# The normed rows of the mixer's chunks are transposed by DMA from SyncE instead of by TensorE and ScalarE

### What does this kernel compute?

```python
y, new_ssm = ssd_scan(xs, dt, a, b, c, state)               # chunks of 128 tokens
y = y + ssd_d[:, None] * xs
y = y.reshape(bsz, l, D_SSD) * silu(z)
yg = y.reshape(bsz, l, 2, 512)
yg = yg * rsqrt(mean(yg * yg, axis=-1, keepdims=True) + EPS)
y_ssd = yg.reshape(bsz, l, D_SSD) * ssd_norm_w
...
y_sc = g_b * causal_dwconv(g_c * h, state, sc_conv_w)
out = concatenate([y_ssd, y_sc], axis=-1) @ w_out
```

### What does the change do?

SyncE issues one DMA transpose a chunk from `yn` into the chunk's place in `x_tok`, once both halves of `yn` are written. TensorE's eight transposes and ScalarE's copy are gone, and so is their entry in the list of PSUM places. ScalarE's squares wait for the DMA's semaphore. SyncE's other work of the loop (scratch stores, loads of the output weights) is written out by rounds between the transposes; before, all stores came first and then all loads, each held by its own wait.

```diff
-        self.p_yT, self.a_yT = sem("p_yT"), sem("a_yT")
+        self.d_yT = sem("d_yT")
...
+WO_LOAD = {8: [0], 9: [1], 10: [2], 11: [3], 12: [4], 15: [5, 6], 16: [7]}
 WO_AT = {9: [0], 10: [1], 11: [2], 12: [3], 15: [4], 16: [5, 6], 17: [7]}
...
 def mixer_places():
-        if 0 <= p:
-            out.append(("yT", p))
...
 def sync_program(e, d, b, s):
+    for r in range(NCH + 1):
+        if r in ROWS_AT[0:2]:
+            scratch_x(ROWS_AT.index(r))
+        if r - 1 in ROWS_AT[0:2]:
+            scratch_dtx(ROWS_AT.index(r - 1))
+        if r - 1 == ROWS_AT[1]:
+            e.wait_ge(s.a_decs, 1)
+            e.dma_start(out=d.scr_dec, in_=b.dec_s[:]).then_inc(s.d_scr, 16)
+        if r == ROWS_AT[2]:
+            scratch_bc()
+        if r >= 1:
+            c = r - 1
+            e.wait_ge(s.a_yn, 2 * c + 2)
+            e.dma_start_transpose(out=b.x_tok[:, c, :].rearrange("p (k t) -> p k t", k=8), in_=b.yn[:]).then_inc(s.d_yT, 16)
+        for n in WO_LOAD.get(r, []):
+            out_weight_row(n)
...
     e.wait_ge(s.d_scr, 16 * 9)
+    e.wait_ge(s.d_yT, 16 * NCH)
     gate(e, s, 2)
...
 def tensor_program(...):
-    def to_features(c):
-        pv = place("yT", c)[:].bitcast(BF16)
-        e.wait_ge(s.a_yn, 2 * c + 2)
-        for j in range(8):
-            last = e.transpose(pv[:, j * 128:(j + 1) * 128], b.yn[:, j * 128:(j + 1) * 128], b.ident_b[:])
-        last.then_inc(s.p_yT, 1)
...
 def scalar_program(...):
     def squares(c):
         e.wait_ge(s.v_gated, c + 1)
         for g in range(2):
             if c >= 1:
-                e.wait_ge(s.p_yT, c)
+                e.wait_ge(s.d_yT, 16 * c)
                 e.wait_ge(s.l_rs2, 2 * (c - 1) + 1)
...
-    def to_features(c):
-        e.wait_ge(s.p_yT, c + 1)
-        act(b.x_tok[:, c, :], mixer_bank(ps, ("yT", c))[:].bitcast(BF16), AF.Copy, s.a_yT)
```

More of the change, by code:

```diff
@@ L461, in mixer_places @@
     for r, ks in enumerate(UNITS):
-        f, t, p = r, r - 1, r - 2
+        f, t = r, r - 1
         if f < NCH:
@@ L596, in sync_program, with scratch_x, scratch_dtx, scratch_bc @@
     e.wait_ge(s.d_p2sx, 16 * 4)
-    for q in range(2):
+    def scratch_x(q):
         e.wait_ge(s.a_sr, q + 1)
         e.dma_start(out=d.scr_xs[:, q * 512:(q + 1) * 512], in_=b.p2sx[:]).then_inc(s.d_scr, 16)
+    def scratch_dtx(q):
         e.wait_ge(s.v_dtx, q + 2)
         e.dma_start(out=d.scr_dtx[:, q * 512:(q + 1) * 512], in_=b.p2sx[:]).then_inc(s.d_scr, 16)
[L602 to L611, removed]
+    def scratch_bc():
+        e.wait_ge(s.a_sr, 3)
+        for g in range(2):
+            e.dma_start(out=d.scr_B[:, g * 512:(g + 1) * 512].rearrange("b (r n) -> b r n", r=4),
+                        in_=b.p2sx[:, g * 128:(g + 1) * 128].unsqueeze(1).to_broadcast([NS, 4, 128])).then_inc(s.d_scr, 16)
+            e.dma_start(out=d.scr_C[:, g * 512:(g + 1) * 512].rearrange("b (r n) -> b r n", r=4),
+                        in_=b.p2sx[:, 256 + g * 128:256 + (g + 1) * 128].unsqueeze(1).to_broadcast([NS, 4, 128])).then_inc(s.d_scr, 16)
+    def out_weight_row(n):
         k, stage = WO_ROWS[n], WO_STAGE[n]
@@ L621, in sync_program @@
         e.dma_start(out=b.wo_f[stage][:], in_=d.w_out_t[:, k, :]).then_inc(s.d_wof[stage], 16)
+    stage_free = {0: (s.p_st, NCH), 5: (s.p_seg, 2 * NCH), 7: (s.p_st, 2 * NCH)}
+    for r in range(NCH + 1):
[14 more added lines that the diff above has]
+            out_weight_row(n)
     e.wait_ge(s.a_fin, 1)
@@ L973, in tensor_program @@
     given_up = {"cb": (s.v_cbm, 1), "gc": (s.a_gc, 1), "h": (s.v_h, 1), "smp": (s.a_smp, 1), "gb": (s.v_gb, 1),
-                "yT": (s.a_yT, 1), "z": (s.a_zs, 1), "sr": (s.a_sr, 1), "zs": (s.a_us, 1), "y2": (s.v_y2, 1), "st": (s.v_hT, 1)}
+                "z": (s.a_zs, 1), "sr": (s.a_sr, 1), "zs": (s.a_us, 1), "y2": (s.v_y2, 1), "st": (s.v_hT, 1)}
     def place(what, n):
@@ L1105, in tensor_program @@
             segments(f, 1)
-        if 0 <= p:
-            to_features(p)
         if 0 <= t < NCH:
```

### What does the profiler show before the change?

One profiled execution on the slowest core, in us unless ns is written; L12 is line 12 of the kernel. 1 busy time (PEld: TensorE's weight loads), 2 busy tenths in 40 slices (PEclk: granted clock), 3 DMA queues, 4 the chain that ended last, 5 costly groups with the idle time before them and its releaser, 6 DMA issues.

```text
span 1157.6 us, 19115 instructions; the slowest of 8 cores (1151.3 to 1157.6 us)
## 1 busy us (share of the span) xinstructions
PE 1035.6 (89%) x6210; PEld 498.5 (43%) x6210; DVE 738.0 (64%) x881; ACT 605.1 (52%) x1116; POOL 180.2 (16%) x278
## 2 busy tenths in 40 slices
PE   3679968798887879799899889999999999999997
PEld 1345533343443434344344344444444444444443
DVE  3669996778696968664899555555555556322222
ACT  4649864665757666642667255555555555211111
POOL 3420100212212121210233211111111110000000
PEclk9789988989898989899999899999999999999999
DMA  8534400101112121166898523333333331233331
GB/s 233 149 55 75 66 2 2 29 2 30 20 32 46 38 46 20 46 119 197 279 322 295 152 67 60 58 59 60 58 56 56 56 55 28 98 111 109 115 116 46
DMA packets 38535, 100.28 MB, mean 87 GB/s; under 512 B 5959, under 2 KB 7991, under 8 KB 38407
## 3 DMA queue, kind: packets, MB, share of 16 engines
q1 hardware_dynamic: 22455, 68.09, 18.2%
q0 software_dynamic: 15984, 30.97, 16.5%
HBM read 103.47 MB, written 26.99 MB: 113 GB/s over the span
## 4 chain that ended last, share of the span: by engine, by line
PE 75%; DVE 7%; ACT 7%; issue 5%; DMA 3%; POOL 2%; SPq 0%; ACTq 0%; DVEq 0%; POOLq 0%
PE Fb L879 3%; PE Fa L879 3%; PE Fe L879 3%; PE Fd L879 3%; PE Fh L879 3%; PE Fc L879 3%; PE Ff L879 3%; PE Fg L879 3%; PE Rc L879 3%; PE Ra L879 3%; PE Rd L879 3%; PE Rb L879 2%; PE Fg L1267 2%; PE Fb L1267 2%; PE p4ba L1174 2%
## 5 line engine op out<-in xcount | busy, mean ns | idle before, releaser
L1671 DVE SCALAR_TENSOR_TENSOR p5acca<-p5rawa,c_cwf,p5acca 128x512 f32<-128x512 f32 x60 | 45.1, 752 | 44.4 <-ACT p5acca L1290 41.3
L1671 DVE SCALAR_TENSOR_TENSOR p5accc<-p5rawc,c_cwf,p5accc 128x512 f32<-128x512 f32 x58 | 43.6, 751 | 42.3 <-ACT p5accc L1290 38.9
L1671 DVE SCALAR_TENSOR_TENSOR p5accb<-p5rawb,c_cwf,p5accb 128x512 f32<-128x512 f32 x58 | 43.6, 751 | 40.7 <-ACT p5accb L1290 37.7
L1029 PE MATMUL SG<-Rhi,lst_b 128*128 128x512 bf16 x64 | 21.5, 421 | 36.0 <-ACT Mbb L1290 19.9
L1290 ACT ACT_TABLE_LOAD x35 | 44.9, 1283 | 16.6 <-DMA p1xa<-xp 6.5
L742 POOL TENSOR_SCALAR rs<-ss 128x2 f32<-128x2 f32 (+1 forms) x17 | 7.0, 414 | 278.8 <-ACT yn L1290 278.7
L1290 ACT ACTIVATE p6ja<-p6ya 128x1024 bf16<-128x1024 f32 (+1 forms) x9 | 9.5, 1056 | 72.2 <-DVE p6ya L1668 72.2
L1290 ACT ACTIVATE p6jb<-p6yb 128x1024 bf16<-128x1024 f32 x8 | 8.5, 1056 | 66.8 <-DVE p6yb L1668 66.8
L797 POOL TENSOR_TENSOR hT<-hT,dec_all 128x1024 f32<-128x1024 f32 x15 | 31.8, 2123 | 27.7 <-ACT hTb L1290 27.7
L1290 ACT ACTIVATE yn<-t 128x512 bf16<-128x512 f32 x32 | 19.8, 621 | 30.2 <-DVE t L1665 30.2
L1671 DVE SCALAR_TENSOR_TENSOR p2accc<-p2rawc,c_cwx,p2accc 128x2048 f32<-128x2048 f32 x12 | 28.2, 2348 | 9.9 <-ACT p2accc L1290 9.1
(11 more groups left out here) (770 smaller groups left out, 2747.2 us busy)
## 6 DMA issues: line engine op xcount, KB each, us to landing
wd<-w_down_t POOLq DMA_DIRECT2D x22, 256.0 KB, 5.4
ssm_s<-oba SPq DMA_DIRECT2D x8, 512.0 KB, 5.7
ssm_s<-obb SPq DMA_DIRECT2D x8, 512.0 KB, 5.3
y_p<-p6oa SPq DMA_DIRECT2D x8, 512.0 KB, 2.9
y_p<-p6ob SPq DMA_DIRECT2D x8, 512.0 KB, 2.9
wo_fa<-w_out_t SPq DMA_DIRECT2D x6, 512.0 KB, 3.8
p4xa<-xp SPq DMA_DIRECT2D x6, 512.0 KB, 6.4
x_d<-p4ya SPq DMA_DIRECT2D x6, 512.0 KB, 4.9
```

The lines of the kernel that those rows point to most:

```text
L1029: last = e.matmul(ps.SG[:, q * 512:(q + 1) * 512], lhsT=b.lst_b[:], rhs=b.Rhi[:, at:at + 512], start=True, stop=True)
L1671: e.scalar_tensor_tensor(out=out, in0=in0, scalar=scalar, in1=in1, op0=ALU.mult, op1=op1).then_inc(sem, 1)
```

### How fast was the old version?

| | before |
|---|---|
| time, median of 3 | 1157.71 us |
| span of the profiled execution (slowest core) | 1157.6 us |
| PE busy | 1035.6 us (89%) |
| DVE busy | 738.0 us (64%) |
| ACT busy | 605.1 us (52%) |
| POOL busy | 180.2 us (16%) |
| PE idle before the segment matmuls (line 1029) | 36.0 us, of it 19.9 ended by ACT `Mbb` |
| `wo_f` load, 512 KB, issue to landing | 3.8 us |
| DMA in the loop, mean | 37 GB/s |
| mean granted TensorE clock | 0.962 |

### Did it help?

The kernel needs nearly the same time, 0.37% less.

The changed kernel takes 1153.86 us (median) against 1157.71 us; the ratio is 0.9963, with a 95% interval of 0.9951 to 0.9975, so by the ratio 4.3 us (2.9 to 5.7 us) were gained. The profiled execution of the changed kernel took 1153.86 us, its slowest core 1152.7 us.

A forecast was written before the change was run, and what follows sets the result against it. The prediction took TensorE to bound two-unit rounds and a chain through VectorE, ScalarE and GpSimd every third, single-unit round; 8.8 + 3 - 1.3 = 10.5 us won gave 1147.2 us, range 1140 to 1157.

The forecast's parts named there:

- stand in the chain in both kinds of round: In the mixer's loop, eight transposes a chunk leave TensorE's queue and the chain of waits: 5.4 + 3.4 = 8.8 us won.
- four chunks at 0.85 us each: In the mixer's single-unit rounds, where the clock was low, removing TensorE's transposes was to win 3.4 us.
- waits for the z gates: ScalarE's dropped copy, just ahead of the z gates, was to win 3 of TensorE's 5.2 us waiting for two z banks.
- Other banks and a longer low clock: In the loop, tiles rotating over other PSUM banks and longer TensorE idling in single-unit rounds were to cost 1.3 us.
- stay hidden behind other work: The added DMA per chunk was to fit the 15.8 us between complete normed rows and the next squares.
- The way to a slower kernel that was feared: A transpose over 16 us delays the squares; at 20 us, 64 us more, about 1220 us; chance of slower 0.21.

### Why the direction was right and the size was not

The main cause of the small gain: in most rounds of the mixer's loop TensorE's queue was the limit only by a little, and close behind it ran a second chain that the change leaves as it was. That chain goes from the exponentials on ScalarE over VectorE's masking of the decays, the taps of the short convolution, two products and the state part to the gating, then over the norm's squares and scale and the cast of the state to the next exponentials, for which TensorE's segment matmuls (the sums of the decays in the bank `SG`) wait. Taking 16 x 0.45 us of TensorE and 16 x 1.01 us of ScalarE away shortened the loop (from TensorE's first scores to its transpose of the short convolution's state) by 5.1 us only, 349.1 to 344.0 us, and the kernel from 1157.71 to 1153.86 us. The forecast had 10.5 us. With one VectorE product of 1.22 us (`Rhi`, for the decays of the next chunk) moved from that chain to behind the gating in both kernels, the same change is worth 12.9 us of loop, 338.4 to 325.5 us. Cores of the two kernels with the same 18.0 us at the low clock show it, so it isn't the clock's. Between rounds with transposes the change is then worth 0.71 to 0.92 us in twelve of thirteen distances from segment matmul to segment matmul, against five of thirteen without the move.

Point by point:

- The transposes were said to stand in the chain in both kinds of round and so to be worth 8.8 us. This step failed. The rows of the chain were right, but a piece of the chain is worth its length only while no other chain is close behind. With the eight transposes put back on TensorE beside the DMA, the loop took 347.6 us against 344.0 us: with the order of banks that goes with them they cost 3.7 us, not 8.8. That is 5.1 us of the 5.4 us by which the forecast was too high. In one long round (two units of the short convolution) the distance from segment matmul to segment matmul fell from 19.30 to 18.98 us, and that from the segment matmul to VectorE's gating stayed at 9.99 and 9.98 us.
- Of the 8.8 us, 3.4 us were four chunks at 0.85 us each, where the clock was low. This part of the term was counted at about double value. In five short rounds (one unit) TensorE pauses for 5.2 to 5.8 us, the granted clock falls from 1.00 to 0.50 during the pause, and it stays low for 6.8 us in both kernels (38.5 us in the loop before and after). The transposes of five chunks lay there, not four. Without them, z matmuls fill the low stretch: their busy time rose from 64.75 to 66.67 us for the same 256 matmuls. A transpose taken out of a stretch of unchanged length saves what it takes at the full clock, 0.45 us. By this estimate, which no run tests alone, the four chunks were forecast 4 x 0.4 = 1.6 us too high; the rest of the 5.1 us is the second chain's.
- Of the waits for the z gates, 3 us were counted as won. The waits did fall, from 7.0 to 3.2 us, but the loop didn't get them: the waits for the exponentials grew by 2.1 us and those for the state sums by 0.8 us. All that the change did besides TensorE's part (ScalarE's copy, the order of SyncE's work, the DMA) comes to 1.4 us of loop. The forecast had 3 - 1.3 = 1.7 us for this; that they nearly agree is luck, since neither of the two terms came about as it was reasoned.
- Other banks and a longer low clock were to give 1.3 us back. The low clock did not get longer. The other order of banks was not tried alone; it did not keep the change from being worth 12.9 us with the VectorE product moved. What was given back went to the second chain, several times as much as was allowed for.
- The DMA transpose was to stay hidden behind other work. Right. It lands in 3.7 us in the median and 10.2 us at most, where about 15 us are free from issue to the next squares, which overwrite the rows (384.87 to 400.02 us in one round), and at least 4.6 us were always left, so no squares waited for it. With the DMA transposes left out altogether the kernel took 1153.53 us, the same as with them. The loop was 1.1 us shorter, at a place where one low-clock stretch lasted 3.4 us and not 6.8 us.
- The way to a slower kernel that was feared, a DMA transpose of over 16 us that holds up the squares, did not occur.

On the clock the Trainium skill, page "TensorE: Matmul & The Clock Gate", section "Part 1: The HAM clock gate (the "warmup" mystery)", lists two states of the clock, 1.2 GHz as the default and again after idling, and 2.4 GHz when busy. The traces of both kernels agree: inside the loop the granted clock is 0.50 for 6.8 us around the end of each of the five pauses of 5.2 to 5.8 us and 1.00 between them, and a slice with 0.63 or 0.77 mixes the two.

On the transpose the Trainium skill, page "DMA: Bandwidth & Descriptors", section "Latency and other measured facts", gives an effective 261 GB/s for a DMA transpose, measured on one kernel; an estimate from that page's figure is 1.0 us for the 262,144 bytes of a chunk. The trace has 3.7 us from issue to landing, which includes the fixed parts of a DMA, so it neither confirms nor contradicts the rate; the measured landing is what counts for the buffer.

### What carries over to other kernels?

Before a piece is counted as won because it stands in the chain of waits, look for the chain that runs beside it: measure from one fixed event of the round (here TensorE's segment matmul) to the last step of the other engines, and see whether anything on that way gets shorter. A removal is worth at most the distance to that second chain, and the better first move may be to shorten it: here moving one product of 1.22 us by a few places on VectorE gave 10.7 us of loop alone and 23.6 us together with the change. Work that ran at the low clock behind a pause is to be counted at its full-clock time if other matmuls stand behind it and the stretch stays as long; this is the estimate above, not a measurement.

### What did the runs show of the hardware?

- A DMA transpose of 128 x 1024 bf16 values from SBUF to SBUF, issued from SyncE, holds the issuing queue for 1.22 us, where a plain load of 512 KB in the loop holds it for 0.40 to 0.55 us. It lands after 3.7 us (3.1 to 10.2 us). It consists of 1056 packets of 248 bytes in the mean: queue 1 went from 22455 packets and 68.09 MB to 39351 and 72.29 MB with sixteen of them.
- The stretches of low clock behind TensorE's pauses inside the loop lasted 6.8 or 3.4 us, nothing in between. After a pause of 5.2 to 5.8 us it was 6.8 us in all five short rounds before and after the change; with the DMA transposes left out, it was 3.4 us in one of them. With the decay product moved the pauses were 3.5 us long, and what followed differed for the same pause: 3.4 us or none in most rounds, 6.8 us in the last short round of the kernel before with the move, and 6.8 us in all five on two of its cores.
- Those two cores show what some 20 us more at the low clock cost this loop. TensorE's clock was at the low level for 41.4 and 41.5 us of it, against 18.0 to 21.4 us on the other six cores of the same execution, and their loop was 2.9 us longer (341.3 against 338.4 us). The kernel before without the move had less low clock than they, 38.5 us, and yet a loop of 349.0 us. So at least 7.7 us of the 10.7 us that the move gave are the shorter chain's, and up to 2.9 us the clock's.
